# Streaming-encoder residual block: projections, convolution and FFN modulation in finer steps, first weights on another queue

## The chip, the cores and the metric

One Trainium2 chip, eight cores. Each core works on one batch item of (4096, 1024) and on nothing of the others. The metric is device time in microseconds of the slowest core. Engines are named as the profile names them: PE (TensorE, with PEld for its weight loads), DVE (VectorE), ACT (ScalarE), POOL (GpSimd), SP (SyncE, which only issues DMAs).

## The reference

One layer, two sub-layers, both on a residual x (per batch item; `c` is a conditioning vector):

```python
mod = silu(c) @ w_ada + b_ada              # 6 vectors of 1024: shift, scale, gate, twice
h = rms_norm(x, g_pre_mix) * (1 + sc_m) + sh_m
z = h @ w_in + b_in                        # 1024 -> q,k,v (512 each), glu_a, glu_b (512), 2 gates (1024)
a = chunked attention(q, k, v) @ w_attn_o  # 8 heads of 64; 64-row chunks see themselves and 8 before
u = causal_dwconv(glu_a * sigmoid(glu_b), width 31)
cb = silu(layer_norm(u)) @ w_conv_o + b_conv_o
x = x + gt_m * rms_norm((sigmoid(gate_a) * a + sigmoid(gate_b) * cb) @ w_mix_o, g_post_mix)
h = rms_norm(x, g_pre_ffn) * (1 + sc_f) + sh_f
u = causal_dwconv(h @ w_up, width 3); val, gt = split(u)    # 2816 channels each
x = x + gt_f * rms_norm((gelu(gt) * val) @ w_down, g_post_ffn)
```

## The kernel before, in words

The 4096 rows are handled in eight slices of 512 rows (`TS`), or 32 tiles of 128. Three passes follow each other, each in a block of its own with a barrier behind it. In each pass one list of steps is written out by hand (`GS`, `AS`, `CS`), and every engine runs through the same list in order, taking out of it what it has to do; waits on semaphores tie the engines together. So the order within the list is the order on each engine, and a step that waits holds back everything behind it on its engine.

**First pass** (`a_sp`, `a_pool`, `a_act`, `a_pe`, `a_dve`). The first two modulation vectors need 2048 columns of `w_ada`: eight loads of 1 MB on SP's queue, in between the first four loads of x (L330, L339), cast by DVE (L485) and multiplied by 128 one-column matmuls (L444). GpSimd's queue loads the GLU weights (L381). Per tile of x: square sum on ACT (L422), power -0.5 on POOL (L271), scaling on DVE (L492), DMA transpose on SP's queue into `hT` (L347). Per slice DVE multiplies and adds the modulation (L507), SP stores the slice to `hTs`, and PE makes the GLU channels (L459, `glu` steps), which go to `u32` through a DVE transpose and a reordering copy on POOL or ACT (L372, L374). Behind its last step POOL prepares the attention bias table (L406, L408).

**Second pass** (`b_*`, order in `att_schedule`). 256 heads (32 tiles times 8), one `sc` step each: scores on PE (L766, L769) into one of two PSUM regions, bias add and row minimum on DVE (L935), exponential on ACT (L820); every two heads one DMA transpose of the probabilities P on SP's queue (L638). `LAG` = 8 heads later `pv` multiplies with V (L785), and `at` normalises four heads at a time on DVE (L940, L944). Between the heads other steps are laid: per slice 8 `qk` and 4 `v` projections of eight matmuls each (L730, L735), whose results ACT or DVE takes from one of two PSUM banks; 32 convolution steps `cv` of 32 matmuls (L746), whose weights are built by `wb`: high parts on ACT (L809), low parts on POOL (L682) in one of two buffers, from a table loaded on POOL's queue (L665). The convolution is done in two halves of the channels' positions; each is followed by `bn` (statistics, DVE L864), `lnm`/`lnv` (mean and variance, with a power on POOL, L691), `ap` (64 normalising operations, on POOL for the first half, L696, on DVE for the second, L896), and 16 `si` steps: DVE transpose (L908), tanh on ACT (L827) into the single buffer `th`, scale on POOL (L703), product on DVE (L837). Before the first head stand all twelve projections of slice 0 with seven `cv` steps among them. The gate weights `wg` are loaded as one DMA on POOL's queue behind the last `cv` (L710), the three output weights behind the last `si` (L714).

**Third pass** (`c_*`, order in `gate_schedule`, `ffn_schedule`, `last_schedule`). First gates, combination and output projection of the mixer (L1299 to L1330), then the FFN: per slice 22 `up` units of 16 matmuls (L1364). For each half ACT writes scale and bias (L1445), DVE adds the other two taps (L1552, L1557) and the correction of the first two columns (L1562), ACT does gelu (L1393), POOL the product (L1219); four `dn` steps of 44 matmuls (L1383) of the slice before stand behind units 1 to 4. The next slice's rows are normalised in four `nrm` steps behind units 8, 11, 14 and 17 (L1533, L1536, transpose on SP's queue); at the fourth, DVE also waits for the transposes and applies the modulation to the whole slice, eight operations (L1542), and PE's first unit of the next slice waits for `n_h`.

## Time and profile before

Three runs: median 2342.02 us, lowest 2337.98, highest 2583.65. The profiled execution took 2328.54 us; its slowest core, core 1, spans 2327.0 us, the eight cores 2311.8 to 2327.0 us with granted clocks of 0.923 to 0.927.

| stretch of core 1, us | what runs | length | PE busy |
|---|---|---|---|
| 0 to 78.8 | modulation, first rows; no GLU matmul yet | 78.8 | 4.5 |
| 78.8 to 226.5 | GLU slices | 147.7 | 118.3 |
| 226.5 to 303.7 | end of the first pass, slice 0's projections, 7 `cv` | 77.2 | 35.0 |
| 303.7 to 866.8 | the 256 heads, and up to the third pass's first matmul | 563.1 | 384.1 |
| 866.8 to 1320 | gates and output projection | 453.2 | 443.7 |
| 1320 to 2327 | FFN | 1007.0 | 946.6 |

Busy time is summed over instructions that overlap with others' waiting; it shows which engine has room. The last column against the third shows where PE waits. A row of the timeline has in square brackets how long the engine had been idle before it and what ended that.

### The profile page before, as it was taken

How to read it: one execution, taken by the hardware profiler on the slowest of the kernel's cores; microseconds unless marked ns; L12 is line 12 of the kernel's file. 1: busy time of each engine (PE TensorE's matmuls, PEld its weight loads, DVE VectorE, ACT ScalarE, POOL GpSimd, SP SyncE). 2: the span in 40 equal slices, each digit the busy share in tenths (PEclk: the TensorE clock that was granted, in tenths of full speed). 3: DMA queues.
4: the chain of work that ended last, by engine and by line, in shares of the span. 5: the costliest groups of instructions: out<-in, count | busy, mean ns of one | idle time of the engine just before them, and what ended most of it. 6: DMA issues, size and time to landing. Idle time of an engine off the chain costs nothing.

```text
span 2327.0 us, 34902 instructions; the slowest of 8 cores (2311.8 to 2327.0 us)
## 1 busy us (share of the span) xinstructions
PE 1932.1 (83%) x10548; PEld 868.2 (37%) x10548; DVE 1316.7 (57%) x2640; ACT 1049.1 (45%) x1892; POOL 654.5 (28%) x754
## 2 busy tenths in 40 slices
PE   0578478658856729999998998989898989899998
PEld 0233233224422314444443433434343434344443
DVE  1566038566657924455543676565747474847573
ACT  1355366447833713333332454444536263636352
POOL 0222683835701110111100032232314131323231
PEclk9989689878977759999999999999999999999999
DMA  9994237656784897799997771212122121212111
GB/s 221 210 290 128 64 85 138 116 115 139 155 156 83 158 183 190 140 167 174 173 155 208 227 258 39 75 42 83 45 73 55 66 61 55 73 47 78 40 37 55
DMA packets 368631, 282.70 MB, mean 121 GB/s; under 512 B 294848, under 2 KB 326976, under 8 KB 364992
## 3 DMA queue, kind: packets, MB, share of 16 engines
q1 hardware_dynamic: 300400, 224.37, 36.9%
q0 software_dynamic: 68048, 56.10, 16.0%
q8 instruction: 88, 1.44, 0.3%
q14 instruction: 95, 0.78, 0.1%
HBM read 209.12 MB, written 67.63 MB: 119 GB/s over the span
## 4 chain that ended last, share of the span: by engine, by line
PE 51%; DMA 5%; DVE 3%; issue 2%; ACT 1%; SPq 0%; POOL 0%; DVEq 0%; POOLq 0%; ACTq 0%
PE ps_all L1364 23%; PE ps_all L1383 13%; PE ps_all L1299 8%; PE ps_all L1330 3%; DMA x1s<-sb_xbuf 3%; PE ps_all L1314 2%; PE ps_all L1317 2%; DMA sb_xbuf<-x 1%; DMA sb_xbuf<-sb_crep 1%; DMA sb_h2T<-sb_crep 1%; DVE sb_acc L1557 0%; DVE sb_xbuf L1542 0%; DVE sb_h2T L1542 0%; DVE sb_acc L1552 0%; ACT sb_acc L1445 0%
## 5 line engine op out<-in xcount | busy, mean ns | idle before, releaser
L820 ACT ACTIVATE sb_P<-sb_sc,sb_mn 128x640 bf16<-128x640 f32 (+4 forms) x256 | 200.6, 794 | 153.2 <-DVE sb_mn L935 123.7
L1299 PE MATMUL ps_all<-sb_hC,sb_R 128*128 128x512 bf16 x1024 | 233.1, 381 | 12.5 <-DMA sb_hC<-hTs 12.5
L1364 PE MATMUL ps_all<-sb_h2T,sb_R 128*128 128x512 bf16 x768 | 178.0, 392 | 26.0 <-DVE sb_acc L1557 17.8
L1552 DVE SCALAR_TENSOR_TENSOR sb_acc<-ps_all,sb_colv,sb_acc 128x511 f32<-128x511 f32 x236 | 170.5, 744 | 48.0 <-ACT sb_acc L1445 47.8
L935 DVE CUSTOM_DVE_ANT_1 sb_sc<-ps_all,sb_nbias 128x640 f32<-128x640 f32 x196 | 157.6, 818 | 68.6 <-ACT sb_P L820 38.8
L1364 PE MATMUL ps_all<-sb_xbuf,sb_R 128*128 128x512 bf16 x768 | 175.4, 388 | 18.1 <-DVE sb_acc L1557 11.9
L1383 PE MATMUL ps_all<-sb_R,sb_gbuf 128*128 128x512 bf16 x816 | 189.2, 379 | 0.0
L1445 ACT ACTIVATE sb_acc<-ps_all,sb_colv 128x512 f32<-128x512 f32 x236 | 183.3, 777 | 0.0
L1219 POOL TENSOR_TENSOR sb_gbuf<-sb_acc 128x512 bf16<-128x512 f32 x94 | 119.7, 1273 | 218.2 <-ACT sb_acc L1393 218.2
L730 PE MATMUL ps_all<-sb_hB,sb_wqkv 128*128 128x512 bf16 x512 | 144.5, 434 | 32.9 <-DMA sb_hB<-hTs 25.6
L1441 ACT ACTIVATE sb_tail<-ps_all 128x2 f32<-128x2 f32 x352 | 60.8, 173 | 230.6 <-PE ps_all L1364 212.7
L1557 DVE SCALAR_TENSOR_TENSOR sb_acc<-ps_all,sb_colv,sb_acc 128x510 f32<-128x510 f32 x236 | 164.7, 740 | 0.0
L682 POOL TENSOR_TENSOR sb_R<-sb_stg,sb_R 32x512 bf16<-32x512 f32 x128 | 147.1, 1149 | 51.6 <-ACT sb_R L809 44.8
L1406 ACT ACTIVATE sb_gbuf<-ps_all,sb_dv 128x512 f32<-128x512 f32 x128 | 81.2, 685 | 166.8 <-PE ps_all L1299 166.8
L459 PE MATMUL ps_all<-sb_hT,sb_wglu 128*128 128x512 bf16 x512 | 118.3, 394 | 45.3 <-DVE sb_hT L507 45.3
L1299 PEld LDWEIGHTS ps_all<-sb_hC,sb_R 128*128 128x128 bf16 x1024 | 100.1, 98 | 133.8 <-issue 15.5
L766 PE MATMUL ps_all<-sb_KT,sb_QT 64*128 64x512 bf16 (+3 forms) x224 | 75.2, 336 | 90.0 <-DVE sb_mn L935 88.9
L1457 ACT ACTIVATE sb_junk<-ps_all 128x1024 bf16<-128x1024 f32 x32 | 32.8, 1025 | 259.5 <-PE ps_all L1383 259.5
L785 PE MATMUL ps_all<-sb_V,sb_PT 128*128 128x65 bf16 x1200 | 88.6, 209 | 49.5 <-DMA sb_PT<-sb_P 49.3
L1568 DVE TENSOR_SCALAR sb_nst<-sb_nst 128x1 f32<-128x1 f32 x32 | 4.9, 154 | 219.8 <-ACT sb_junk L1457 219.8
L1364 PEld LDWEIGHTS ps_all<-sb_h2T,sb_R 128*128 128x128 bf16 x768 | 76.1, 100 | 125.9 <-issue 42.9
L1364 PEld LDWEIGHTS ps_all<-sb_xbuf,sb_R 128*128 128x128 bf16 x768 | 75.9, 100 | 115.4 <-issue 30.4
(170 smaller groups left out, 3439.8 us busy)
## 6 DMA issues: line engine op xcount, KB each, us to landing
sb_rbuf<-x1s SPq DMA_DIRECT2D x64, 512.0 KB, 3.5
sb_xa<-x SPq DMA_DIRECT2D x32, 512.0 KB, 5.4
sb_xbuf<-x SPq DMA_DIRECT2D x32, 512.0 KB, 5.3
x1s<-sb_xbuf SPq DMA_DIRECT2D x32, 512.0 KB, 9.3
out<-sb_rbuf SPq DMA_DIRECT2D x32, 512.0 KB, 2.7
wupb<-w_up POOLq DMA_DIRECT2D x16, 704.0 KB, 13.1
sb_R<-w_ada SPq DMA_DIRECT2D x8, 1024.0 KB, 18.6
hTs<-sb_hT SPq DMA_DIRECT2D x8, 1024.0 KB, 6.5
```

The lines of the kernel that those rows point to most:

```text
L459: mm = pe.matmul(bank(2 * (u % 3) + half), lhsT=wglu[:, dc, half * 512 + i * 128:half * 512 + (i + 1) * 128], rhs=hT[s % 3][:, dc, :], sta ...
L682: o = pool.tensor_tensor(out=W[m % 2][r, :, 2:4, 32 * g:32 * g + 32], in0=stg[m % 2][r, :, :].rearrange("p g (t n) -> p g t n", t=2), in1= ...
L730: mm = pe.matmul(pb, lhsT=wqkv[:, dc, b * 128:(b + 1) * 128], rhs=hB[a % 2][:, dc, :], start=(dc == 0), stop=(dc == 7))
L820: act.activation(out=P[m % NP][:, (b % 2) * w:(b % 2 + 1) * w], in_=sc[n % NSC][:, 0:n1 + n2], func=AF.Exp, scale=-1.0, bias=mn[:, b:b + 1 ...
L935: dve.tensor_tensor_reduce(out=dst, in0=src, in1=table, op0=ALU.add, op1=ALU.min, scale=1.0, scalar=first, accum_out=low).then_inc(*S_dve. ...
L1219: pool.tensor_tensor(out=pr[n % NPR], in0=a[:, 1, :], in1=a[:, 0, :], op=ALU.mult).then_inc(*pr_pool.tick(n))
L1299: mm = pe.matmul(bank(2 * (n % 2) + half), lhsT=wg[:, dc, half * D + b * 128:half * D + (b + 1) * 128], rhs=hC[a % 2][:, dc, :], start=(dc ...
L1364: mm = pe.matmul(bank(2 * (n % 2) + half), lhsT=wup[c][:, dc, half, :], rhs=h2T[mt % 2][:, dc, :], start=(dc == 0), stop=(dc == 7))
L1383: mm = pe.matmul(bank(4 + 2 * (c % 2) + half), lhsT=pr[(22 * mt + cc) % NPR][:, c * 128:(c + 1) * 128], rhs=wdn[cc][:, half * 512:(half + ...
L1445: act.activation(out=a[:, half, :], in_=bank(2 * (n % 2) + half), func=AF.Identity, scale=w2, bias=b).then_inc(*up_act.tick(n, half))
L1552: dve.scalar_tensor_tensor(out=a[:, half, 1:TS], in0=bank(2 * (n % 2) + half)[:, 0:TS - 1], scalar=w[half][1], in1=a[:, half, 1:TS], op0=A ...
L1557: dve.scalar_tensor_tensor(out=a[:, half, 2:TS], in0=bank(2 * (n % 2) + half)[:, 0:TS - 2], scalar=w[half][0], in1=a[:, half, 2:TS], op0=A ...
```

## The change

First pass: `w_ada` comes in 16 loads of contiguous 4 KB rows (one 128-row chunk, 1024 columns) on POOL's queue, GLU weights in four loads behind them; x and transposes have SP's queue to themselves. The casts stand in four groups of four behind the rows' steps 1, 3, 5 and 7; the modulation's matmuls accumulate over eight PSUM banks. The bias table is prepared at row step 26 instead of behind the last step. `hB0`, the first slice for the second pass, and the staging table for the convolution weights share memory with the x buffers; they are loaded, and the first two weight sets built, in the first pass.

Second pass: projections and `cv` are cut into halves (`qk`/`q2`, `v`/`v2`/`ve`, `cv`/`c2`/`ce`), each placed at a position counted in heads. Before the first head stand slice 0's projections with five `cv`, over four PSUM banks. `at` stands one head later. `bn` has 16 steps, `ap` is split evenly between POOL and DVE in both halves, `si` steps stand 1.2 heads apart. `wg` is loaded in eight parts 7 heads apart, the output weights in four, 4 heads apart, from head 234 on.

Third pass: `nrm` stands behind units 6, 9, 12 and 15, and the modulation is a step of its own, `md`, two operations behind each of the units 18 to 21.

```diff
+    at = []
+    for t in range(1, NS):
+        proj = [("qk", t, c) for c in (4, 5, 6, 7, 0, 1, 2, 3)] + [("v", t, i) for i in range(4)]
+        for n, u in enumerate(proj):
+            g = 32 * (t - 1) + 0.3 + 2.5 * n
+            at += [(g, u), (g + 1, ("q2",) + u[1:] if u[0] == "qk" else ("v2",) + u[1:])]
+            if u[0] == "v":
+                at.append((g + 2, ("ve",) + u[1:]))
+    def step(m, g):
+        p, q = m // 16, m % 16
+        at.extend([(g, ("cv", p, q)), (g + 1, ("c2", p, q)), (g + 2, ("ce", p, q))])
+        if m + 2 < 32:
+            at.append((g + 1.5, ("wb", (m + 2) // 16, (m + 2) % 16)))
+    for m in range(5, 16):
+        step(m, 0.6 + 4.2 * (m - 5))
+    for m in range(16, 32):
+        step(m, 106.6 + 3.9 * (m - 16))
+    for p, g in ((0, 47.5), (1, 170.5)):
+        at += [(g + 1.5 * k, ("bn", p, k)) for k in range(16)]
+        at += [(g + 25, ("lnm", p, 0)), (g + 27, ("lnv", p, 0))]
+        for k in range(4):
+            at += [(g + 35 + 5 * k + i, ("ap", p, 4 * k + i)) for i in range(4)]
+            at += [(g + 40.2 + 5 * k + 1.2 * i, ("si", p, 4 * k + i)) for i in range(4)]
+    at += [(172 + 7 * i, ("ld", i, 0)) for i in range(8)] + [(234 + 4 * i, ("ld", 8 + i, 0)) for i in range(4)]
...
+    proj = [("qk", 0, c) for c in (4, 5, 6, 7, 0, 1, 2, 3)] + [("v", 0, i) for i in range(4)]
+    for n, u in enumerate(proj):
+        if u[0] == "qk":
+            order += [u, ("q2",) + u[1:]]
+        else:
+            order += [u, ("v2",) + u[1:], ("ve",) + u[1:]]
+        if n % 2 == 1 and n < 10:
+            order += [("cv", 0, m), ("c2", 0, m), ("ce", 0, m), ("wb", 0, m + 2)]
...
+    for n in range(256):
         order.append(("sc", n // 8, n % 8))
+        if n >= LAG:
+            m = n - LAG
+            order.append(("pv", m // 8, m % 8))
+            if m % 4 == 0 and m:
+                order.append(("at", (m - 1) // 8, (m - 1) % 8 // 4))
+        while at and at[0][0] < n + 1:
+            order.append(at.pop(0)[1])
...
+def bank_uses():
+    table, last, n = {}, {}, 0
+    uses = [u for u in AS if u[0] in ("qk", "v", "cv", "lnm")]
+    first = AS.index(("sc", 0, 0))
+    for u in uses:
+        i = (0, 4, 1, 6)[n % 4] if AS.index(u) < first else n % 2
+        n += 1
+        table[u] = (i, last.get(i))
+        last[i] = u
+    return table
...
-            if s + 1 < NS and c in (8, 11, 14, 17):
-                order.append(("nrm", s + 1, (c - 8) // 3))
+            if s + 1 < NS and c in (6, 9, 12, 15):
+                order.append(("nrm", s + 1, (c - 6) // 3))
+            if s + 1 < NS and c >= 18:
+                order.append(("md", s + 1, c - 18))
...
+        if u[:2] == ("comb", NS - 1) and u[2] == 7:
+            order += [("md", 0, i) for i in range(4)]
...
+            x01 = hB0[:].rearrange("p c n -> p (c n)").bitcast(F32)
+            xa = [x01[:, 0:D], x01[:, D:2 * D], stgb[:].rearrange("p a g n -> p (a g n)"), sb(p0, "xa", [128, D], F32)[:]]
...
-                    for h in (2 * n, 2 * n + 1):
-                        if h >= 6:
-                            sp.wait_ge(*wab_dve.at(h - 6))
-                        sp.dma_start(out=waf[h % 6], in_=wada_v[:, :, h * 256:(h + 1) * 256]).then_inc(*l_wada[n].tick(h))
...
-                for h in range(2):
-                    for half in range(2):
-                        o = half * 512 + h * 256
-                        pool.dma_start(out=wglu[:, :, o:o + 256],
-                                       in_=win_v[:, :, 1536 + o:1792 + o]).then_inc(*l_glu[h].tick(half))
+                for h in range(16):
+                    o = h // 8 * D
+                    pool.dma_start(out=waf[h], in_=wada_v[:, h % 8, o:o + D]).then_inc(*l_wada[h // 4].tick(h))
+                for i in range(4):
+                    pool.dma_start(out=wglu[:, 2 * i:2 * i + 2, :],
+                                   in_=win_v[:, 2 * i:2 * i + 2, 1536:2560]).then_inc(*l_glu.tick(i))
...
+                        if n == 26:
+                            pool.wait_ge(*l_nb.at(0))
+                            pool.wait_ge(*l_far.at(0))
+                            pool.tensor_scalar(out=nbias[:, 0, :], in0=nbias[:, 0, :], scalar1=-1.0, scalar2=None, op0=ALU.mult)
+                            for h in range(8):
+                                o = pool.tensor_scalar(out=nbias[:, 1 + h, :], in0=nbias[:, 1 + h, :], scalar1=farb[:, h:h + 1],
+                                                       scalar2=-1.0, op0=ALU.subtract, op1=ALU.mult)
+                            o.then_inc(*nb_pool.tick(0))
+                            pool.wait_ge(*nb_pool.at(0))
...
+                            pool.wait_ge(*wab_dve.at(15))
+                            for i in range(4):
+                                pool.dma_start(out=wqkv[:, 2 * i:2 * i + 2, :],
+                                               in_=win_v[:, 2 * i:2 * i + 2, 0:1536]).then_inc(*l_qkv.tick(i))
...
+                        if n == NB - 6:
+                            pool.wait_ge(*a_xn.at(NB - 1))
+                            pool.wait_ge(*a_sq.at(NB - 1))
+                            pool.wait_ge(*s_hT[0].at(0))
+                            pool.dma_start(out=hB0[:], in_=hT_d[0]).then_inc(*l_hB[0].tick(0))
+                            for m in range(2):
+                                load_stage(pool, m)
...
                 reorder(NB - 1, 1, pool)
+                pool.wait_ge(*u_pool.at(NB - 1))
+                for m in range(2):
+                    build_low(pool, m)
+                pool.wait_ge(*wb_pool.at(1))
+                for m in (2, 3):
+                    load_stage(pool, m)
...
+                act.wait_ge(*z_pool.at(0))
+                for m in range(2):
+                    build_high(act, m)
...
-                for h in range(8):
+                for h in range(16):
+                    dc, half = h % 8, h // 8
                     pe.wait_ge(*wab_dve.at(h))
-                    for oc in range(2):
-                        col = 3584 + h * 2 + oc
-                        for dc in range(8):
-                            mm = pe.matmul(psum[:, col:col + 1], lhsT=wab[h][:, dc, oc * 128:(oc + 1) * 128],
-                                           rhs=cactb[:, dc:dc + 1], start=(dc == 0), stop=(dc == 7))
+                    for oc in range(8):
+                        mm = pe.matmul(bank(oc)[:, half:half + 1], lhsT=wab[h][:, oc * 128:(oc + 1) * 128],
+                                       rhs=cactb[:, dc:dc + 1], start=(dc == 0), stop=(dc == 7))
...
-                        if n < 4:
-                            for h in (2 * n, 2 * n + 1):
-                                dve.wait_ge(*l_wada[n].at(2 * n + 1))
-                                dve.tensor_copy(out=wab[h], in_=waf[h % 6]).then_inc(*wab_dve.tick(h))
...
+                        if n < 8 and n % 2:
+                            for h in range(2 * n - 2, 2 * n + 2):
+                                dve.wait_ge(*l_wada[n // 2].at(2 * n + 1))
+                                dve.tensor_copy(out=wab[h], in_=waf[h]).then_inc(*wab_dve.tick(h))
...
+                        for dc in range(0, 4) if k == "qk" else range(4, 8):
                             mm = pe.matmul(pb, lhsT=wqkv[:, dc, b * 128:(b + 1) * 128], rhs=hB[a % 2][:, dc, :],
                                            start=(dc == 0), stop=(dc == 7))
-                        mm.then_inc(*qk_pe.tick(a, b))
-                    elif k == "v":
-                        for dc in range(8):
+                        if k == "q2":
+                            mm.then_inc(*qk_pe.tick(a, b))
...
+                    elif k == "ap" and b % 4 < 2:
+                        for i in range(4 * b, 4 * b + 4):
...
-                        pool.dma_start(out=wg, in_=win_v[:, :, 2560:4608]).then_inc(*l_wg.tick(0))
...
+                    elif k == "ld":
+                        if a == 0:
+                            pool.wait_ge(*cv_pe.at(1, 15))
+                        if a == 8:
+                            pool.wait_ge(*si_tr.at(31))
+                        if a < 8:
+                            pool.dma_start(out=wg[:, a, :], in_=win_v[:, a, 2560:4608]).then_inc(*l_wg.tick(a))
+                        elif a < 10:
+                            t, src = ((wao, wao_d), (wco, wco_d))[a - 8]
                             pool.dma_start(out=t, in_=src.rearrange("(c p) n -> p c n", p=128)).then_inc(
-                                *l_wo[i].tick(0))
+                                *l_wo[a - 8].tick(0))
+                        else:
+                            h = slice(4 * (a - 10), 4 * (a - 10) + 4)
+                            pool.dma_start(out=wmo[:, h, :],
+                                           in_=wmo_d.rearrange("(c p) n -> p c n", p=128)[:, h, :]).then_inc(
+                                *l_wo[2].tick(a - 10))
...
+                    elif k == "ap" and b % 4 >= 2:
...
+                    elif k == "md":
+                        if c == 0:
                             for s in range(4):
                                 dve.wait_ge(*n_tr.at(mt, s))
-                            for dc in range(8):
-                                o = dve.tensor_scalar(out=h2T[mt % 2][:, dc, :], in0=h2T[mt % 2][:, dc, :],
-                                                      scalar1=modc[:, A2 + dc:A2 + dc + 1],
-                                                      scalar2=modc[:, B2 + dc:B2 + dc + 1], op0=ALU.mult, op1=ALU.add)
-                            o.then_inc(*n_h.tick(mt, c))
+                        for dc in (2 * c, 2 * c + 1):
+                            o = dve.tensor_scalar(out=h2T[mt % 2][:, dc, :], in0=h2T[mt % 2][:, dc, :],
+                                                  scalar1=modc[:, A2 + dc:A2 + dc + 1],
+                                                  scalar2=modc[:, B2 + dc:B2 + dc + 1], op0=ALU.mult, op1=ALU.add)
+                        o.then_inc(*n_h.tick(mt, c))
```

## Rows read from the trace of the kernel before

**Rows 1.** Stretches: length, busy PE PEld DVE ACT POOL, PEclk, DMA share, GB/s
```profile
0.00:78.80 78.80, 4.54 (x128) 4.12 (x129) 20.12 (x43) 10.71 (x18) 8.40 (x17) 1.00 1.08 232
78.80:226.50 147.70, 118.25 (x512) 51.18 (x512) 95.14 (x166) 79.43 (x125) 38.42 (x45) 0.91 0.85 211
```
**Rows 2.** The same: heads 0-31, 32-63, 128-159, 224-255 of the second pass
```profile
303.70:371.00 67.30, 53.68 (x496) 27.36 (x496) 33.15 (x124) 46.50 (x81) 51.38 (x52) 0.87 0.43 97
371.00:427.00 56.00, 45.70 (x299) 18.80 (x297) 45.45 (x158) 30.34 (x41) 13.82 (x6) 0.88 0.72 136
...
576.30:636.30 60.00, 51.07 (x616) 27.07 (x612) 40.72 (x93) 51.70 (x77) 46.47 (x46) 1.00 0.77 162
...
783.60:828.70 45.10, 32.85 (x230) 13.88 (x230) 38.54 (x97) 32.30 (x40) 8.56 (x11) 0.50 0.91 163
```
**Rows 3.** Timeline (start, length, line, operation, idle before), first pass
```profile
59.90 2.36 DVE L485 CAST sb_R<-sb_R 128x2048 bf16<-128x2048 f32 x2 [4.16 <-DMA sb_R<-w_ada]
...
126.25 15.58 PE L459 MATMUL ps_all<-sb_hT,sb_wglu 128*128 128x512 bf16 x64 [16.21 <-DVE sb_hT L507]
```
**Rows 4.** Timeline from the first pass into the second
```profile
231.88 10.69 POOL L408 TENSOR_SCALAR sb_nbias<-sb_nbias,sb_farb 128x320 f32<-128x320 f32 x8
...
252.12 5.43 PE L730 MATMUL ps_all<-sb_hB,sb_wqkv 128*128 128x512 bf16 x16 [25.60 <-DMA sb_hB<-hTs]
...
265.24 1.86 PE L746 MATMUL ps_all<-sb_R 128*128 128x64 bf16 x32 [7.69 <-POOL sb_R L682]
```
**Rows 5.** Timeline: building of convolution weights, and one projection
```profile
290.07 4.77 POOL L682 TENSOR_TENSOR sb_R<-sb_stg,sb_R 32x512 bf16<-32x512 f32 x4
...
296.02 4.77 POOL L682 TENSOR_TENSOR sb_R<-sb_stg,sb_R 32x512 bf16<-32x512 f32 x4
...
441.93 1.89 PE L730 MATMUL ps_all<-sb_hB,sb_wqkv 128*128 128x512 bf16 x8
```
**Rows 6.** Timeline: LayerNorm and swish steps on GpSimd and VectorE
```profile
439.33 39.52 POOL L696 TENSOR_SCALAR sb_R<-sb_R,sb_ln 128x128 f32<-128x128 f32 x51
...
479.70 0.69 DVE L837 SCALAR_TENSOR_TENSOR sb_uT<-sb_th,sb_yv 128x512 bf16<-128x512 f32 x1 [29.42 <-POOL sb_yv L703]
...
480.49 0.82 ACT L827 ACTIVATE sb_th<-sb_yv,sb_dv 128x512 f32<-128x512 f32 x1 [29.80 <-DVE sb_uT L837]
...
482.43 0.65 DVE L837 SCALAR_TENSOR_TENSOR sb_uT<-sb_th,sb_yv 128x512 bf16<-128x512 f32 x1
...
723.39 2.14 DVE L896 TENSOR_SCALAR sb_R<-sb_R,sb_ln 128x128 f32<-128x128 f32 x8 [7.65 <-POOL sb_ln L691]
```
**Rows 7.** DMA issues (issuer, count, KB each, us from issue to landing)
```profile
sb_R<-w_in POOLq DMA_DIRECT2D x1, 4096.0 KB, 27.5
```
**Rows 8.** Timeline: TensorE behind late transposes of P
```profile
670.63 0.43 PE L785 MATMUL ps_all<-sb_V,sb_PT 128*128 128x65 bf16 x5 [20.60 <-DMA sb_PT<-sb_P]
...
848.76 0.71 PE L785 MATMUL ps_all<-sb_V,sb_PT 128*128 128x65 bf16 x10 [20.62 <-DMA sb_PT<-sb_P]
```
**Rows 9.** One line: ns min/median/max, first and last start
```profile
L492 DVE TENSOR_SCALAR sb_xn<-sb_xa,sb_ast x32: 752/754/7887, 29.3 to 202.2; 128x1024 bf16<-128x1024 f32 x32
```
**Rows 10.** Timeline: GpSimd copy, VectorE operation starting inside it
```profile
139.27 1.05 POOL L372 COPY sb_R<-sb_ut 128x512 bf16<-128x512 bf16 x1
139.49 1.39 DVE L492 TENSOR_SCALAR sb_xn<-sb_xa,sb_ast 128x1024 bf16<-128x1024 f32 x1 [0.86 <-POOL sb_ast L271]
```
**Rows 11.** Timeline: a slice border of the FFN (seven such)
```profile
1528.21 0.15 DVE L1562 TENSOR_TENSOR sb_acc<-sb_acc,sb_corr 128x4 f32<-128x4 f32 x1
...
1536.75 2.67 DVE L1542 TENSOR_SCALAR sb_h2T<-sb_h2T,sb_modc 128x512 bf16<-128x512 bf16 x8 [3.21 <-DMA sb_h2T<-sb_crep]
...
1541.54 9.29 PE L1364 MATMUL ps_all<-sb_xbuf,sb_R 128*128 128x512 bf16 x32 [5.93 <-DVE sb_GP L1557]
```
**Rows 12.** Chain of waits: the unit whose weights are read before that border
```profile
1525.09 3.63 PE ps_all L1364 x16
```
**Rows 13.** Busy time just behind that border, columns as in Rows 1
```profile
1541.00:1545.00 4.00, 3.46 (x9) 1.29 (x10) 3.82 (x8) 0.63 (x1) 1.27 (x1) 0.50 0.00 0
```

242 lines of the change are left out of this document (95 added, 147 removed).

## The prediction

> **What bounds the kernel now.** I read the busy time by stretch first: up to 78.8 us TensorE waits for the modulation while the DMA engines are full (share 1.08, 232 GB/s), and in the GLU stretch it is busy 118 of 148 us [rows 1]. The second pass is the loose part: no engine is full in any stretch; heads 32-63 take 56.0 us with VectorE at 45.5, heads 128-159 take 60.0 with TensorE and ScalarE at 51 and 52 [rows 2]. The timeline shows why: the engines wait for each other in list order, with some long stops [rows 6, 8]. The FFN is bound by TensorE, except for one stop at each of seven slice borders [rows 11]. All sums are made against the profiled 2328.5 us; the median of the runs is 13.5 us more, and I add that at the end.
>
> **First pass, start.** The eight loads of w_ada in 1 KB pieces on SP's queue delay x and the transposes; the last cast ends at 62.3 [rows 3], the first GLU matmul comes at 78.8. After: 8.4 MB of w_ada and 2.1 MB written of GLU weights lie in one queue, 10.5 MB; at 232 GB/s [rows 1] that is 45 us from 2 us on, and the 16.5 us from the last cast to the first GLU matmul, spent on row tiles 4 to 7 and the modulation, I leave behind it: 63. Gain 16. Bounds: if x and transposes get on in between, those 16 us shrink and the gain is 28; if transposes stand still until GpSimd's loads have landed, and with them SP's queue, it is 4. I stay between, since behind the 4 MB gate load a transpose did stand still: issued in the middle of its 27.5 us, TensorE lay idle 20.6 [rows 7, 8]. The casts (16 of half the size), the matmuls (128 as before) and the 20 DMA issues of GpSimd cost nothing; the loads cover them. The Trainium skill, "DMA: Bandwidth & Descriptors", section on queues, rings and completion order, says that each DMA engine serves its queues in turn, packet by packet; by that alone SP's work would get on beside GpSimd's, and the gain would be the 28. The row of the gate load speaks against it.
>
> **First pass, rest.** The 16.2 us of idle ahead of slice 2 [rows 3] fall into the load of the q, k, v weights; in rows three times as long I take 4 of them off (0 to 8). The bias table, 11.7 us of GpSimd (1.0 and 10.7 [rows 4]), moves into row step 26. Behind it GpSimd owes VectorE the power of tile 27, about 9 us late; VectorE's queue has the GLU products of slice 5 and the modulation of slice 6 behind that, and TensorE reached slice 6 only 2 us after its modulation was done. It catches up little: cost 8.5 (0 to 10). At the end stand now two weight builds of 4.8 us and two loads' issue instead of the table's 11.7, so the barrier falls as before.
>
> **Start of the second pass.** TensorE waited until 252.1 for the slice's load and until 265.2 for the first weights [rows 4]; both are there now at 244.0. Two projections (1.9 each [rows 5]) bring cv 0 through at 250; the third weight set follows by ScalarE and GpSimd at 257.6, and GpSimd then makes one every 5.95 us (from 290.07 to 296.02 [rows 5]), which lets cv 4 end at 270.4. Two V projections behind it: first head at 274.2 instead of 303.7. Gain 29.5 (24 to 32; the table of PSUM banks removes waits of at most 2 us).
>
> **The heads.** 557.5 us lie between the first head and the end of the pass at 861.2. By the new positions:
> - Heads 0-46 hold 11 cv. 11 builds of 5.95 are 65.5; stretches with nine builds (53.6) took 67.3 and 60.0 [rows 2], a factor of 1.19: 78.
> - Heads 47-86: projections and bn. VectorE's 45.45 us per 32 heads are 1.42 a head; it was busy 81% [rows 2]. Half steps let a head wait for TensorE for 0.95 us instead of 1.9, so I take 90%: 1.58 a head, 63.
> - Heads 87-105: 16 swish steps. th is one buffer, so each goes round tanh, GpSimd, product: 480.49 to 483.08, 2.6 us [rows 6]; with 0.8 for a head's own operation ahead of it 3.4, by 16: 55 (the spacing of 1.2 heads asks for less).
> - Heads 106-169: 16 cv; 60.0 per 32 [rows 2] is 1.88 a head, with half steps 1.75: 112. ScalarE (51.7 per 32) forbids under 103.
> - Heads 170-209 and 210-229 repeat 63 and 55.
> - Head 230 to the end: 26 heads at 1.15 are 30, bounded by the transposes' DMA (share 0.91 at 1.41 a head [rows 2]); the output weights write as much as the gate weights, 27.5 us of DMA [rows 7]: 57.
>
> Sum 483. Against it stand the stops that go: 29.4 behind 51 normalising operations of GpSimd, 19.9 and part of 20.6 behind weight loads, 7.7 behind the power [rows 6, 8], 78 together; the 483 give about 74 back, so this counts hardly any pace won by the halves.
>
> **Port between VectorE and GpSimd.** Both now normalise at once. No row shows that pair. Nearest: a VectorE scaling that takes 0.75 took 1.39 when it began inside a GpSimd copy, and once 7.9 [rows 9, 10]. VectorE's 8 operations took 2.14 [rows 6]; if each waits for GpSimd's 0.78 (39.52 over 51), the 64 cost 50 more; if none overlap, nothing. GpSimd runs ahead of the heads and overlaps about half the groups, and not all of a wait is on the path: 15. Heads 498: gain 59.5. The Trainium skill, "SBUF — State Buffer", section on who interferes with whom, speaks against this split: VectorE in its two-port modes and GpSimd hold one port pair exclusively, and whoever comes second is blocked for the whole instruction. By that rule to the full the sum would be 35 us worse.
>
> **FFN.** At a border TensorE stood 5.93 us, since VectorE waited 3.21 for the transpose and then spent 2.67 [rows 11]. Now the transposes are long done. But n_h comes from the last md, behind the taps of unit 21: those end 3.3 us after TensorE's unit (1525.1 to 1528.4 [rows 11, 12]), plus 0.67 for two operations: TensorE stands 4.0. Seven borders: 13.5. Behind each stop the clock was 0.50, 1.2 instead of 2.4 GHz [rows 13]; it may vanish with a shorter stop, I count 1.5 in all. Gain 15 (5 to 29). VectorE needs 2.8 of each unit's 3.5 us, so md's 0.67 does not push it over. What stands in the gate stage is untouched.
>
> Sum: 16 + 4 - 8.5 + 29.5 + 59.5 + 15 = 115.5. From 2328.5: 2213; from the median 2342.0: **2226**.
>
> **Rivals.** (1) The halves work as balance: each stretch goes at its busiest engine's pace, 70, 60, 42, 108, 60, 42 and, with loads hidden, 43 us: 425, without port waits. For it: no engine is full today. Against: ScalarE, TensorE and VectorE are all near it. 73 less: 2153.
> (2) TensorE's clock. In heads 224-255 it was 0.50 throughout, unnoticed, as there was little for it to do [rows 2]. If it stays at 1.2 GHz under the bn and swish stretches, 45.70 busy at 0.88 become 80 per 32 heads, 2.5 a head, 75 us more over 80 heads; a full engine wins the clock back, so half: 2264.
> (3) Little happens: the first loads hold SP's queue (no 20), the heads keep 1.88 where cv run, spread loads stop a transpose each, and VectorE pays the port in full. 20 + 8 + 10 + 35: 2299, within the resolution.
> (4) Slower: the swish loop. At heads 87-105 and 210-229 GpSimd has normalising groups of four (3.1 us) between swish steps; VectorE's product waits for GpSimd's scale, and heads queue behind it. If each loop meets two groups, 9.6 us instead of 3.4, 32 loops add 198: 2425. It decides from 7.0 us a loop for no gain. Against: there are only eight groups per half beside 16 loops, and half of them run before the first.
>
> **How the numbers follow.** Forecast 0.55, (1) 0.20, (2) 0.17, (3) 0.05, (4) 0.03. Faster by over 2% (about what a measurement here tells from no change), below 2295: forecast, (1) and nearly all of (2), 0.90; within 0.07; slower 0.03. The range, 2155 to 2275, takes in the forecast with its bounds, (1) and the most of (2); outside lie (3), (4) and the tails.
>
> **What would show it.** Right: first GLU matmul near 63, a TensorE stop of about 8 us ahead of slice 6, first head 30 us nearer to the last GLU matmul, no wait over 10 us on P's transposes, borders of 4 us instead of 5.9. Wrong: heads 47-86 over 1.75 us each, swish steps over 5 us apart, VectorE's normalising above 0.6 us each, a first GLU matmul after 72, or GpSimd's power behind the bias table off TensorE's path.

## The result, and the profile after

The changed kernel takes 2315.4 us against 2340 before: a ratio of 0.989, 95% interval 0.987 to 0.992. It is 1% faster, not the 5% of the forecast, and 40 us outside its range; to a change within 2% the prediction gave 0.07. (The medians of all runs, 2315 and 2506, cannot be set against each other: some executions of either program run with a lowered clock, and the ratio leaves those out.) The profiled execution took 2315.37, its span 2313.8 (core 3). The size of the gain is not sharp: the 2340 rests on two executions (2338 and 2342), the profiled one of the kernel before took 2328.5, and by the medians of the spans in the two profiles, 2320.4 and 2307.1, the gain is 13 us instead of 25. The stretches below explain those 13.

To see where the time went, one core is not enough: the slowest core before was core 1, after it is core 3. So I took a few marks from the trace of all eight cores and the median over the cores of each stretch between them. "Heads" are counted by ScalarE's exponentials (L820 before, L880 after).

```
stretch, us (median of 8 cores)           before   after   gain   forecast gain
start to first GLU matmul                   77.5    74.9    2.6        16
GLU slices 0 and 1                          46.7    53.0   -6.3         4   (slice 1's start to slice 2's: 29.0, 34.9)
GLU slices 2 to 4                           55.9    55.8    0.1         -
slice 5's start to slice 6's                16.1    26.0   -9.9        -8.5
slices 6 and 7                              29.4    30.3   -0.9         -
last GLU matmul to first head               79.1    53.5   25.6        29.5
heads 0-46                                  82.0    92.2  -10.2      (to 78)
heads 46-87                                 96.3    66.6   29.7      (to 63)
heads 87-106                                36.6    50.0  -13.4      (to 55)
heads 106-170                              141.0   144.9   -3.9      (to 112)
heads 170-210                               87.2    67.4   19.8      (to 63)
heads 210-230                               31.4    59.4  -28.0      (to 55)
head 230 to the third pass                  74.9    68.3    6.6      (to 57 + 6)
third pass to first "up" matmul            460.3   462.7   -2.4         0
"up" matmuls                               958.3   952.5    5.8        15
```

Medians of stretches need not add up to the median of the whole.

Busy time by stretch of the changed kernel (columns as in [rows 1]): the first two stretches, then heads 0 to 31, 128 to 143 and 144 to 159.

```profile
0.00:75.10 75.10, 5.64 (x129) 4.79 (x130) 20.94 (x51) 10.68 (x18) 16.16 (x33) 1.00 1.03 248
75.10:240.70 165.60, 119.78 (x512) 51.29 (x512) 94.99 (x166) 79.19 (x125) 52.76 (x58) 0.87 0.78 195
294.00:358.40 64.40, 51.93 (x444) 23.92 (x445) 32.49 (x120) 42.01 (x74) 42.92 (x44) 0.84 0.47 100
558.00:592.30 34.30, 26.27 (x286) 13.12 (x282) 18.61 (x44) 25.60 (x38) 20.63 (x20) 0.95 0.82 160
592.30:627.10 34.80, 28.53 (x291) 13.80 (x292) 20.14 (x46) 23.71 (x35) 21.25 (x21) 0.90 0.66 122
```

Against [rows 1] the first stretch is hardly shorter and the second 18 us longer with the same TensorE work. Against [rows 2], heads 128 to 159 take 69 us instead of 60, with every engine less busy than before: the half steps made no engine fuller. Five readings explain most of this.

**The start.** Timeline of SP's queue: start, length of the issue, operation.

```profile
17.35 16.65 SPq L392 DMA_TRANSPOSE sb_hT<-sb_xn  x1
34.75 14.97 SPq L392 DMA_TRANSPOSE sb_hT<-sb_xn  x1
...
89.75 17.57 SPq L392 DMA_TRANSPOSE sb_hT<-sb_xn  x1
```

One transpose kept SP's queue for 15 to 18 us while GpSimd's loads ran, against 1.2 to 1.7 us when nothing else does. How they share is in the DMA view of 18 to 33 us, and of 90 to 107 us, beside the load of the q, k, v weights (queue: packets, MB, share of the 16 engines):

```profile
q0 software_dynamic: 1103, 4.01, 91.4%
q1 hardware_dynamic: 1040, 0.40, 10.5%
...
q0 software_dynamic: 852, 2.47, 94.0%
q1 hardware_dynamic: 788, 0.20, 8.8%
```

The transposes did not stand still. Of GpSimd's queue (q0) and SP's (q1) as many packets went through, one for one; but q0's had 4 or 3 KB and q1's 256 bytes. A 128 x 1024 tile in bf16 is 1024 such packets, 64 for each engine, and 64 turns of 0.25 us are the 16 us (16.65 over 64 is 0.26). The kernel before fits in: beside its q, k, v load, written in rows of 1 KB, two transposes took 10.3 and 9.1 us.

```profile
93.30 10.32 SPq L347 DMA_TRANSPOSE sb_hT<-sb_xn  x1
...
104.90 9.14 SPq L347 DMA_TRANSPOSE sb_hT<-sb_xn  x1
```

**Slice 2 and slice 6.** TensorE's timeline of the first pass, and what was ahead of slice 6:

```profile
75.09 15.58 PE L525 MATMUL ps_all<-sb_hT,sb_wglu 128*128 128x512 bf16 x64 [3.95 <-DVE sb_hT L575]
92.52 13.97 PE L525 MATMUL ps_all<-sb_hT,sb_wglu 128*128 128x512 bf16 x64 [1.85 <-DVE sb_hT L575]
128.56 16.15 PE L525 MATMUL ps_all<-sb_hT,sb_wglu 128*128 128x512 bf16 x64 [22.06 <-DVE sb_hT L575]
...
187.54 10.86 POOL L442 TENSOR_SCALAR sb_nbias<-sb_nbias,sb_farb 128x320 f32<-128x320 f32 x8
198.61 0.57 POOL L284 TENSOR_TENSOR sb_ast<-sb_ast,sb_mhalf 128x1 f32<-128x1 f32 x1 [0.21 <-POOL sb_nbias L442]
199.35 1.36 DVE L554 TENSOR_SCALAR sb_xn<-sb_xa,sb_ast 128x1024 bf16<-128x1024 f32 x1 [10.67 <-POOL sb_ast L284]
...
210.32 16.23 PE L525 MATMUL ps_all<-sb_hT,sb_wglu 128*128 128x512 bf16 x64 [12.00 <-DVE sb_hT L575]
```

The 16.2 us of idle ahead of slice 2 [rows 3] became 22.1 us. VectorE's timeline shows what ended it, after the change and (second fence) before:

```profile
113.93 6.96 POOL L450 MEMSET sb_R<- 128x4096 bf16 x2
...
114.16 7.88 DVE L554 TENSOR_SCALAR sb_xn<-sb_hB,sb_ast 128x1024 bf16<-128x1024 f32 x1 [0.87 <-POOL sb_ast L284]
...
125.64 2.66 DVE L575 TENSOR_SCALAR sb_hT<-sb_hT,sb_modc 128x512 bf16<-128x512 bf16 x8
```
```profile
123.31 2.67 DVE L507 TENSOR_SCALAR sb_hT<-sb_hT,sb_modc 128x512 bf16<-128x512 bf16 x8 [1.68 <-DMA sb_hT<-sb_xn]
```

Before, slice 2's modulation starts 0.1 us after the slice's last transpose has landed, on all eight cores. After, that transpose lands no later (some 120 us in the median, both times), but the modulation starts 5.2 to 6.1 us behind it. In between stands the scaling of tile 12. It takes 7.88 us instead of 0.75, since GpSimd clears the two buffers of convolution weights beside it, and it starts late: x of tile 12 waited in SP's queue behind the transpose of 17.6 us. One scaling of this length lies in the first pass of every core in every profile of this document; before the change it was over before the last transpose. No run moves the memsets.

The bias table did what the forecast said: the power of tile 27 behind it, VectorE idle for 10.7 us, TensorE for 12.0.

**Banks.** What TensorE waited for while heads 106 to 170 ran (sum, times, longest):

```profile
PE ps_all L790 <- ACT sb_QT L863: 6.8, 2, 4.5
PE ps_all L797 <- DVE sb_V L907: 5.7, 4, 2.1
PE ps_all L790 <- ACT sb_KT L866: 5.3, 4, 2.0
PE ps_all L790 <- DVE sb_R L915: 5.2, 4, 1.9
```

Each is a first matmul of a projection or convolution step that waits until the bank of another one is evicted. Before, such waits came to a few us.

**Spread loads that are not spread.** GpSimd's issues of the gate weights (L765) and output weights (L768, L772), and what came of the latter:

```profile
639.61 2.17 POOL L765 DMA_DIRECT2D sb_R<-w_in  x4 [8.38 <-PE ps_all L811]
...
775.43 0.82 POOL L768 DMA_DIRECT2D sb_R<-w_attn_o  x1
...
776.99 1.50 POOL L772 DMA_DIRECT2D sb_R<-w_mix_o  x2
...
787.24 23.40 SPq L701 DMA_TRANSPOSE sb_PT<-sb_P  x3
803.84 0.43 PE L851 MATMUL ps_all<-sb_V,sb_PT 128*128 128x65 bf16 x5 [19.49 <-DMA sb_PT<-sb_P]
```

The list puts seven and four heads between these loads, but nothing ties GpSimd to the heads: four gate loads left within 2 us, all output loads within 3, and the second stop of [rows 8] is there again with 19.5 us. The first, near head 170, did shrink: 16.5 to 21.4 us on the eight cores before, 3.7 to 8.0 on seven of them now and under 3 on one.

**The feed-forward borders.** TensorE's timeline at the second of them, with a stop in the first slice that was not there before (in a second fence the four us behind the border, columns as in [rows 1]):

```profile
1380.92 3.61 PE L1422 MATMUL ps_all<-sb_h2T,sb_aC 128*128 128x512 bf16 x16 [3.55 <-DVE sb_GP L1616]
...
1540.88 4.42 PE L1422 MATMUL ps_all<-sb_h2T,sb_R 128*128 128x512 bf16 x10 [4.12 <-DVE sb_h2T L1601]
```
```profile
1541.00:1545.00 4.00, 4.00 (x10) 1.32 (x9) 0.00 (x0) 0.39 (x2) 0.74 (x5) 0.50 0.00 0
```

The border's stop is 4.12 us instead of 5.93 [rows 11], but still a clock of 0.50, 1.2 GHz, behind it, as in [rows 13].

In the third pass TensorE of core 3 stood 13.85 and 4.3 us for residual rows. On the core that the profile before shows, core 1, it stood 3.3 and 5.0 us there, but the other seven had 9 to 15; by stops of over 2.5 us the medians of the eight cores are 13 us before and 15 after. On core 3 GpSimd issued the second conversion of w_down at 1208.66 and SP the load of x at 1209.05; before, on core 1, SP came first (1226.06 against 1226.25).

```profile
1208.66 0.57 POOL L1302 DMA_DIRECT2D wdnb<-w_down  x1
...
1209.05 0.33 SPq L1183 DMA_DIRECT2D sb_xbuf<-x  x1
```

Over the eight cores this stretch lost 2.4 us. I did not test it; the runs below have 460 to 463 us there without any edit to it, so the 2.4 us are within their scatter.

### The profile page after: what moved, and what is told of

It reads as the page before. It is cut to its first block, busy times and chain, and to the rows that moved or that the text cites. A ratio compares the mean times of both kernels' runs of the same rounds, so it can differ in the third digit from the quotient of the medians.

```text
span 2313.8 us, 35004 instructions; the slowest of 8 cores (2296.6 to 2313.8 us)
## 1 busy us (share of the span) xinstructions
PE 1947.6 (84%) x10548; PEld 862.2 (37%) x10548; DVE 1323.6 (57%) x2648; ACT 1048.1 (45%) x1892; POOL 672.5 (29%) x779
## 4 chain that ended last, share of the span: by engine, by line
PE 50%; DMA 5%; DVE 4%; issue 3%; SPq 1%; ACT 1%; POOL 0%; DVEq 0%; ACTq 0%; POOLq 0%
PE ps_all L1422 21%; PE ps_all L1441 13%; PE ps_all L1357 8%; DMA x1s<-sb_xbuf 4%; PE ps_all L1388 3%; PE ps_all L1372 2%; PE ps_all L1375 2%; DVE sb_acc L1616 1%; DVE sb_acc L1611 1%; SPq L1227 1%; DVE sb_xbuf L1601 0%; DVE sb_h2T L1601 0%; DMA sb_xbuf<-sb_crep 0%; DVE sb_GP L1616 0%; DMA sb_rbuf<-x1s 0%
## 5 line engine op out<-in xcount | busy, mean ns | idle before, releaser
L880 ACT ACTIVATE sb_P<-sb_sc,sb_mn 128x640 bf16<-128x640 f32 (+4 forms) x256 | 199.9, 792 | 175.9 <-DVE sb_mn L993 129.2
L1357 PE MATMUL ps_all<-sb_hC,sb_R 128*128 128x512 bf16 x1024 | 234.6, 383 | 13.2 <-DMA sb_hC<-hTs 13.2
L790 PE MATMUL ps_all<-sb_hB,sb_wqkv 128*128 128x512 bf16 x512 | 151.6, 429 | 43.8 <-PEq L592 20.5
L1277 POOL TENSOR_TENSOR sb_gbuf<-sb_acc 128x512 bf16<-128x512 f32 x94 | 119.7, 1273 | 213.9 <-ACT sb_acc L1451 213.9
L317 POOL TENSOR_TENSOR sb_R<-sb_stgb,sb_R 32x512 bf16<-32x512 f32 x128 | 147.1, 1149 | 82.3 <-ACT sb_R L308 76.2
L1464 ACT ACTIVATE sb_gbuf<-ps_all,sb_dv 128x512 f32<-128x512 f32 x128 | 80.9, 683 | 164.2 <-PE ps_all L1357 164.2
L832 PE MATMUL ps_all<-sb_KT,sb_QT 64*128 64x512 bf16 (+3 forms) x224 | 77.4, 346 | 55.2 <-DVE sb_mn L993 54.9
L284 POOL TENSOR_TENSOR sb_cst<-sb_cst,sb_mhalf 128x1 f32<-128x1 f32 x32 | 17.8, 557 | 348.5 <-DVE sb_cst L1548 348.5
```

The costliest lines, as they stand in the source:

```text
L317: o = pool.tensor_tensor(out=W[m % 2][r, :, 2:4, 32 * g:32 * g + 32], in0=stg[m % 2][r, :, :].rearrange("p g (t n) -> p g t n", t=2), in1= ...
L790: mm = pe.matmul(pb, lhsT=wqkv[:, dc, b * 128:(b + 1) * 128], rhs=hB[a % 2][:, dc, :], start=(dc == 0), stop=(dc == 7))
L880: act.activation(out=P[m % NP][:, (b % 2) * w:(b % 2 + 1) * w], in_=sc[n % NSC][:, 0:n1 + n2], func=AF.Exp, scale=-1.0, bias=mn[:, b:b + 1 ...
L1277: pool.tensor_tensor(out=pr[n % NPR], in0=a[:, 1, :], in1=a[:, 0, :], op=ALU.mult).then_inc(*pr_pool.tick(n))
L1357: mm = pe.matmul(bank(2 * (n % 2) + half), lhsT=wg[:, dc, half * D + b * 128:half * D + (b + 1) * 128], rhs=hC[a % 2][:, dc, :], start=(dc ...
```

## The experiments

All ratios are to the kernel before, on the same chip. Stretches are medians of eight cores as above. First passes of the same code differ by some 4 us between runs (slice 2 starts at 124.9 to 129.2 in the runs that left it alone), so small differences are read from the stretch that was edited. The expectations count with 126.8 for the changed kernel's start of slice 2 and 33.8 for the stretch from slice 1's start to it; over all eight cores these are 128.2 and 34.9. "Head 170" below is the stretch from the exponential of head 169 to that of head 170.

**1. Evictions at once.** Half steps stay; V and convolution evictions move up behind the second half.

```diff
-                at.append((g + 2, ("ve",) + u[1:]))
+                at.append((g + 1.001, ("ve",) + u[1:]))
-        at.extend([(g, ("cv", p, q)), (g + 1, ("c2", p, q)), (g + 2, ("ce", p, q))])
+        at.extend([(g, ("cv", p, q)), (g + 1, ("c2", p, q)), (g + 1.001, ("ce", p, q))])
```

> The changed kernel with one edit: the eviction of a V projection or a convolution step stands right behind the second half of its matmuls in the list, no longer one head later. Theory A (a unit now holds one of the two free PSUM banks for three heads, and TensorE waits for the bank): from head 106 to head 170 some 125 us instead of 144.9, heads 0 to 46 some 85 instead of 92.2, in all about 2288 us instead of 2315.4. Rival B (cutting the steps in halves costs by itself, the bank is only where it shows, and the wait moves from TensorE to VectorE): less than 5 us on the whole, 2310 to 2315.

Measured: ratio 0.986 (0.982 to 0.990), median span 2289.7 against 2307.1. Heads 0 to 46: 82.7 (from 92.2), as theory A had it. Heads 106 to 170: 140.4, only 4.5 less, where theory A had 125. But this hides two things that cancel: heads 106 to 169 went from 142.0 to 128.8, and head 170 from 0.8 to 11.6, since there TensorE now stands 8 to 11 us for transposes of P behind the gate loads. What is left of bank waits ahead of it are waits for ScalarE's evictions, which were at once already (TensorE's waits from 505 to 628 us of this kernel):

```profile
PE ps_all L811 <- ACT sb_QT L863: 5.1, 2, 2.6
PE ps_all L790 <- ACT sb_KT L866: 4.3, 4, 2.0
PE ps_all L790 <- ACT sb_QT L863: 2.8, 1, 2.8
```

**2. Full steps.** The same places in the list, `g + 0.001` for the second half and `g + 0.002` for the eviction.

> The changed kernel, with the two halves of each projection and convolution step together again and the eviction right behind; positions in the list as they are. Theory A (banks held too long): heads 106 to 170 back to the pace before, 1.87 a head, 120 us instead of 144.9, heads 0 to 46 at 80 to 85 instead of 92.2; about the same as with the eviction alone moved, 2285. Rival B (the halves themselves cost): as here 2285, but the run with only the eviction moved stays near 2312. Rival C (the pace is set by the density of the steps, neither halves nor banks): nothing changes, 2310 to 2320.

Measured: 0.985 (0.981 to 0.989), median span 2287.0. Heads 0 to 46: 80.9. Heads 106 to 170: 131.2, of which head 170 takes 9.9; the 63 ahead of it take 121.4, where the kernel before took 119.7. Heads 170 to 210: 70.2 against 63.6 in experiment 1, so there the halves pay. TensorE's waits from 505 to 628 us of this kernel:

```profile
PE ps_all L832 <- DVE sb_mn L993: 7.7, 11, 2.0
PE ps_all L790 <- ACT sb_KT L866: 2.5, 2, 1.7
PE ps_all L790 <- ACT sb_QT L863: 2.4, 3, 1.4
```

Beside convolution half steps cost 7.4 us more even with their evictions at once (128.8 against 121.4), so B has a share. Two more runs ask why.

**3. ScalarE's build in two pieces**, on top of experiment 1.

```diff
-            at.append((g + 1.5, ("wb", (m + 2) // 16, (m + 2) % 16)))
+            at.extend([(g + 1.5, ("w1", (m + 2) // 16, (m + 2) % 16)), (g + 2.5, ("wb", (m + 2) // 16, (m + 2) % 16))])
```

> The run with evictions at once and half steps, in which ScalarE's part of a convolution weight (four copies, 2.53 us in one piece) is cut into two and two, the second pair a head later. Theory (in heads 106 to 170 what is left of the loss is TensorE waiting for the eviction of a projection that stands in ScalarE's list behind the build): 133 us instead of 140.4 between heads 106 and 170, heads 0 to 46 unchanged or 2 us less, 2290 against 2297 in fast runs. Rival (halves cost by TensorE's own order, whatever ScalarE does): 139 to 142; or GpSimd, which now starts a head later, makes it 145 and more.

Measured: 0.986 (0.984 to 0.988), heads 106 to 170 in 139.5, and without head 170 127.5 instead of 128.8. The theory falls: the 2.5 us block on ScalarE is not what TensorE waits behind.

**4. Only convolution steps in halves**, projections whole, evictions at once.

> The changed kernel, with projections in full steps, convolution steps in halves a head apart, and evictions right behind. Theory A (a half step holds one of two banks across a head, and with both kinds cut both banks are held when the next unit comes; with only one kind cut there is a free one): heads 106 to 170 at 130 to 134 us, near the 131.2 of full steps, TensorE's waits for ScalarE's evictions below 6 us against 14.9. Rival B (each cut of a convolution step costs by itself in TensorE's order): 137 to 141, near the 140.4 of halves everywhere. Whole kernel 2290 to 2297 by A, 2297 to 2305 by B.

Measured: 0.985 (0.982 to 0.987), heads 106 to 170 in 130.5; TensorE's waits for ScalarE's evictions fall to about 8 us per core (14.9 with both kinds cut; B expected no fall, A one to below 6). Theory A holds in the main: a half step keeps one of two free banks across a head, and when both kinds are cut, the third unit finds both taken. Cutting convolution steps alone costs 1.3 us. Heads 170 to 210 take 73.8: without cut projections the gain there is gone.

The stop near head 170 blurs these sums, so here are the stretches beside it (us, medians of the eight cores):

```
                                    heads 106-169: length, TensorE waits in all,   head 170   heads
                                      for ScalarE's, for VectorE's evictions                  174-210
kernel before                       119.7    17.5     4.8     0.0                    20.8      80.2
changed kernel                      142.0    30.5    14.7    15.5                     0.8      57.1
1, evictions at once                128.8    21.6    18.1     1.2                    11.6      56.9
3, and the build in two pieces      127.5    19.6    13.8     0.0                    11.5      57.0
4, only convolution in halves       122.7    18.2     9.2     1.3                     7.1      63.9
2, full steps                       121.4    14.8     5.8     0.0                     9.9      62.9
```

Of the 20.6 us between the changed kernel and full steps in heads 106 to 169, 13.2 are the late evictions and 6.1 the cut projections beside cut convolution steps. The same cut of the projections pays 6 to 7 us in heads 174 to 210.

**5. Halves only beside LayerNorm and swish.** The cut below shows the projections; convolution steps are whole everywhere, and evictions follow at once.

```diff
+            h = 1 if 46 < g < 104 or 169 < g < 208 else 0.001
-            at += [(g, u), (g + 1, ("q2",) + u[1:] if u[0] == "qk" else ("v2",) + u[1:])]
+            at += [(g, u), (g + h, ("q2",) + u[1:] if u[0] == "qk" else ("v2",) + u[1:])]
```

> The changed kernel, with half steps only where no convolution step runs (heads 46 to 103 and 169 to 207), full steps elsewhere, evictions right behind. Theory (halves pay where the other engines have no 2.5 us block, and cost where ScalarE's build of a convolution weight, 2.53 us in one piece, stands ahead of the eviction that TensorE waits for): heads 46 to 87 at 66.6 as with halves instead of 69.5 with full steps, 170 to 210 at 64 instead of 70, the rest as with full steps: 6 to 9 us less than full steps everywhere, 2288 against 2297 in fast runs. Rival (the stretches are not independent, a gain in one is a later wait in the next): within 2 us of full steps.

Measured: 0.978 (0.975 to 0.981, so 2% is likely but not certain), median span 2270.2. Heads 170 to 210: 64.4, as expected; 106 to 170: 128.3. Heads 46 to 87 took 70.2, no better than full steps: that half of the expectation missed, and I have no cause for it (the changed kernel's own code takes 66.6 to 68.3 there in the other runs). Of the 17 us against experiment 2, 5 are a shorter first pass and 2 a shorter gate stage, which the edit doesn't touch; 8.7 lie in the second pass, inside the 6 to 9 expected.

**6. The bias table spread** over row steps 20 to 28, one operation each.

> The changed kernel, with the nine operations of the bias table spread over row steps 20 to 28 of the first pass, one behind each power, instead of all in step 26. Theory A (the block of 11.7 us held up the power of tile 27, and so slice 6): from the start of slice 5 to the start of slice 6 17 us instead of 26.0, and the first pass ends 8 to 9 us earlier: 2306. Rival B (what is late at slice 6 is the transposes or the loads, not the power): 25 us stay, 2315. Rival C (each operation delays its own tile's power by 1.2 us and nine tiles hand the delay on): the slices 4 to 7 start 1 us later each, gain 4 or less.

Measured: slice 5's start to slice 6's 16.7 us instead of 26.0, end of the first pass 231.4 instead of 240.2, median span 2296.9. Theory A. The ratio of the timed runs, 0.9895 (0.987 to 0.992), doesn't resolve 9 us from the changed kernel's own 0.989; the stretch does.

**7. w_ada on SP's queue again**, in the new pieces.

> The changed kernel, with the sixteen w_ada loads issued by SP between the loads of x, as before the change, but in their new 4 KB pieces. Theory T (a transpose beside another queue's load takes a turn per packet, 64 small packets on each DMA engine, so 15 to 17 us each while GpSimd's queue moves 4 KB packets): in one queue the transposes come behind all 8.4 MB instead, the first GLU matmul at 76 to 80 us against 74.9, the rest of the kernel unchanged: 2313 to 2322. Rival (GpSimd's queue was the wrong place for these loads, SP's the right one, the pieces of 4 KB alone would have gained the 16 us): first GLU matmul at 63 to 68, 2303 to 2308.

Measured: first GLU matmul at 77.4, kernel 0.992 (0.990 to 0.994). Theory T; neither queue is right by itself.

**8. w_ada in 1 KB packets.** Each load now takes 256 columns of four chunks.

> The changed kernel, with the sixteen w_ada loads on GpSimd's queue cut by columns, four chunks of weights by 256 columns each, so that their packets are 1 KB and no longer 4 KB; the bytes and the number of loads stay. Theory T (each DMA engine takes one packet of SP's queue, then one of GpSimd's; a transpose is 64 packets of 256 bytes on each engine, so its time is 64 turns): the transposes of tiles 1 to 3 take 5 to 6 us each instead of 16.7, 15.0 and 6.6; the first GLU matmul comes at 60 to 64 us instead of 74.9; the third slice waits for the q, k, v load as before, so some of it is given back there: whole kernel 2303 to 2312. Rival (transposes stand still while GpSimd's queue is loaded, whatever the packets): 74.9 stays, 2315.

Measured: 73.2 for the first GLU matmul. The test didn't happen: the packets kept 4 KB, as the DMA view of 20 to 30 us shows (3.06 MB in 838 packets, 3.7 KB each), and the transposes took 15.2 and 14.8 us.

```profile
q0 software_dynamic: 838, 3.06, 95.6%
```

**9. q, k, v weights by columns**, where the cut does change the packets.

```diff
-                                pool.dma_start(out=wqkv[:, 2 * i:2 * i + 2, :],
-                                               in_=win_v[:, 2 * i:2 * i + 2, 0:1536]).then_inc(*l_qkv.tick(i))
+                                pool.dma_start(out=wqkv[:, :, 384 * i:384 * i + 384],
+                                               in_=win_v[:, :, 384 * i:384 * i + 384]).then_inc(*l_qkv.tick(i))
```

> The changed kernel, with the four q, k, v loads cut by columns (384 each) instead of by rows, so that a packet is 768 bytes instead of 3 KB. Theory T (turns): the transpose beside that load takes 7 to 8 us (64 turns of 80 and 31 ns) instead of 17.6, and from slice 1's start to slice 2's 24 to 28 us go by instead of 33.8; gain 6 to 10, 2306 to 2309. Rival (the bytes of the load count, not the packets; 4.2 MB more have to go through either way, and more packets only cost more): 33.8 or more, 2315 to 2320.

Measured: the transposes beside the load, and the packets of 90 to 97 us (1085 for 0.82 MB, some 760 bytes each):

```profile
89.39 7.83 SPq L392 DMA_TRANSPOSE sb_hT<-sb_xn  x1
...
109.12 7.38 SPq L392 DMA_TRANSPOSE sb_hT<-sb_xn  x1
```
```profile
q0 software_dynamic: 1085, 0.82, 92.5%
q1 hardware_dynamic: 834, 0.21, 33.7%
```

7.4 to 7.8 us each, as the turns had it, instead of 17.6, though here the turns are not strictly one for one (1085 packets to 834). From slice 1's start to slice 2's 31.9 us: better than 34.9, but not the 24 to 28 expected, since three transposes now lie beside the load instead of one, and the last of them lands no earlier (some 121 us in the median). What came back is the scaling of tile 12: it starts at 101.5 to 105.6 us and is over in time, and the modulation again starts 0.1 us after the last transpose. Median span 2292.7; of its 14 us only 3 are in the edited stretch, the rest is scattered.

**10 and 11. The casts of w_ada earlier, then the first modulation too.** First, four casts behind each of tiles 0 to 3. Second, VectorE also takes the modulation of slice 0 ahead of tiles 4 to 7.

```diff
-                        if n < 8 and n % 2:
-                            for h in range(2 * n - 2, 2 * n + 2):
+                        if n < 4:
+                            for h in range(4 * n, 4 * n + 4):
... (the wait in the loop follows suit)
-                for k, s, i in GS:
+                for k, s, i in GS[:4] + [("mod", 0, 0)] + GS[4:8] + GS[9:]:
```

> The changed kernel, with VectorE's casts of w_ada four behind each of the tiles 0 to 3, no longer behind tiles 1, 3, 5 and 7. Theory (the casts stood in VectorE's list behind tiles 5 and 7, whose x came late since SP's queue hung in the transposes; the weights themselves had landed at 45 to 50): the modulation of slice 0 no longer waits for tiles 4 to 7, first GLU matmul at 62 to 66 instead of 74.9, bounded by the transposes of tiles 2 and 3 (issued until 57.8). Rival (the weights land late, about 68): 74 to 76. In either case the third slice's start at 126.8 moves by less, as the q, k, v load is in its way: whole kernel 2305 to 2315.

> The changed kernel, with the casts of w_ada four behind each of tiles 0 to 3 and, on VectorE, the modulation of slice 0 ahead of tiles 4 to 7. Theory (with early casts alone 70.1, since the modulation stood behind tile 7, whose x came when SP's queue was through the slow transposes): first GLU matmul at 60 to 64, bounded by the transpose of tile 3, issued until about 57, and the last GLU weights, landed at about 60. Slice 2 then starts 3 to 8 us earlier than 126.8. Whole kernel 2304 to 2311. Rival (tiles 4 to 7, now later on VectorE, hold the transposes and loads behind them): slice 1 waits instead, no gain beyond early casts, 2310.

Measured: first GLU matmul at 70.1 with the casts alone, outside the 62 to 66 expected, since the modulation still stood behind tile 7; 64.4 with both. The last casts in the changed kernel, then VectorE's and TensorE's timeline of the second run:

```profile
68.16 2.49 DVE L559 CAST sb_R<-sb_wqkv 128x1024 bf16<-128x1024 f32 x4
```

```profile
47.32 0.17 DVE L570 COPY sb_modc<-sb_modT 128x8 f32<-128x8 f32 x1
61.42 2.67 DVE L575 TENSOR_SCALAR sb_hT<-sb_hT,sb_modc 128x512 bf16<-128x512 bf16 x8 [13.93 <-DMA sb_hT<-sb_xn]
...
64.73 15.06 PE L525 MATMUL ps_all<-sb_hT,sb_wglu 128*128 128x512 bf16 x62 [17.87 <-DVE sb_hT L575]
```

The modulation's vectors are there at 47.5; in the changed kernel they came at 71.6, since the last casts stood in VectorE's list behind tiles 5 and 7, whose x hung behind the slow transposes. But slice 2 starts at 124.7 instead of 128.2: 10.5 us won at the start are 3.5 once slice 2 has waited for the q, k, v load, the transposes beside it and the scaling of tile 12 (its modulation starts 4.5 to 6.2 us after its last transpose here too). Kernel 0.991 both times.

**12. Modulation one unit earlier** in the feed-forward list.

```diff
-            if s + 1 < NS and c >= 18:
-                order.append(("md", s + 1, c - 18))
+            if s + 1 < NS and 17 <= c <= 20:
+                order.append(("md", s + 1, c - 17))
```

> The changed kernel, with the four modulation steps of a feed-forward slice behind units 17 to 20 instead of 18 to 21. Theory A (at a border TensorE waits 4.1 us for the last modulation step, which stands in VectorE's list behind the taps of unit 21; the clock then lies at half for 4 to 5 us because TensorE stood): the stops at the seven borders go to under 1 us and the granted clock behind them stays at 1.0, so that a slice takes 115 to 117 us instead of 122.1: 35 to 45 us in all, 2272 to 2280. Rival B (the stop is the taps and PSUM banks of the border's units, the modulation only the label; it stays at 3 to 4 us): 2310 to 2316. Rival C (the stop goes, the slow clock comes anyway at the border, as the load of TensorE changes there): 118 us a slice, gain 28.

Measured: 0.976 (0.974 to 0.978), "up" matmuls 913.0 us instead of 952.5. A border, and the clock behind it:

```profile
1644.56 7.07 PE L1422 MATMUL ps_all<-sb_xbuf,sb_R 128*128 128x512 bf16 x32 [0.67 <-DVE sb_xbuf L1601]
```
```profile
1645.00:1649.00 4.00, 4.00 (x20) 1.85 (x19) 2.86 (x5) 1.91 (x5) 2.70 (x9) 1.00 0.02 4
```

Theory A: 39.5 us for moving four entries of the list by one place. The stop falls to 0.67 us and the clock stays at 1.00, 2.4 GHz; in four us TensorE does 20 matmuls instead of 10. The seven stops themselves are 24 of the 39.5 (seven times 4.12 less 0.67); the other 15, some 2 us a border, come with the clock.

**13. The feed-forward part alone**, on the kernel before.

> The kernel before, with the feed-forward part of the change alone: row steps at units 6, 9, 12, 15, modulation in four steps behind units 18 to 21. Theory (as in the changed kernel: the stop at each border 4.1 instead of 5.9 us, a slice 1.0 to 1.5 us shorter, and a new stop of 3 to 6 us in the first slice, where the earlier row step meets the loads of w_down): the feed-forward pass 5 to 6 us shorter, 2332 to 2334 in fast runs against 2338, a ratio of 0.997 to 0.998. Rival (the 7 us that the gate pass and the first slice lost belong to the other parts of the change): 8 to 13 us shorter.

Measured: 0.997 (0.993 to 1.002), not resolved; by the trace "up" matmuls 951.3 instead of 958.3, third pass unchanged (460.1), and a stop of 4.1 us in the first slice at 1388. So the new stop belongs to this part; the 2.4 us of the gate stage don't show here.

**14. All together**: 5, 6, 9, 10, 11 and 12, and the row steps of the first feed-forward slice at units 8, 11, 13, 15.

> The changed kernel with what the runs before favoured put together: half steps only beside LayerNorm and swish of heads 46 to 103 and 169 to 207, evictions at once, bias table spread over nine row steps, q, k, v weights loaded by columns, casts of w_ada behind tiles 0 to 3 and the modulation of slice 0 ahead of tile 4, feed-forward modulation steps behind units 17 to 20, and the row steps of the first feed-forward slice at units 8, 11, 13, 15. If the gains add up (34 for the second pass, 9 for the table, 3 for the loads, 5 to 8 for the start, 40 for the borders if theory A of the run with the early modulation holds, 3 for the first slice): 2215 to 2230. If the first pass's gains overlap (each is bounded by the q, k, v load): 2225 to 2240. If the border's stop stays: 2255 to 2270.

Measured: 2225.6 us, ratio 0.955 (0.954 to 0.957): 4.5% faster than the kernel before and, by the two ratios, 3.5% faster than the changed one. Its median span is 2214.7, 92 us under the changed kernel's, and the parts add up as in the first of the three cases.

**15. The same, with the loads tied to the heads.**

```diff
+                        n = 172 + 7 * a if a < 8 else 234 + 4 * (a - 8)
+                        pool.wait_ge(*S_pe.at(n - 1))
```

> The combined kernel, with one thing added: ahead of each gate and output weight load GpSimd waits until TensorE has made the scores of the head at whose place in the list the load stands (172, 179, ..., 221 and 234, 238, 242, 246). Theory (the loads were never spread, GpSimd ran ahead and issued four and four in a row; a load of 0.5 MB alone is 8 turns of a DMA engine, so a transpose beside it is late by 3 us at most): the stop of about 10 us near head 169 goes, and the transposes of P there take under 4 us each; of the 18 us at the output weights little goes, as they lie close together and the DMA engines are full there: 8 to 14 us in all, 2212 to 2218 against 2225.6. Rival (heads 170 to 230 are full on the DMA side, the same bytes cost the same later): within 3 us of 2225.

Measured: 0.958 (0.955 to 0.962), no better. GpSimd's issues are spread now:

```profile
607.48 0.58 POOL L767 DMA_DIRECT2D sb_R<-w_in  x1 [12.80 <-PE ps_all L837]
...
625.92 0.53 POOL L767 DMA_DIRECT2D sb_R<-w_in  x1 [17.87 <-PE ps_all L837]
```

The stop at head 170 went (106 to 170 in 119.0 instead of 130.1), and came back as 7.1 us in heads 170 to 210 and 7.2 from head 230 on. The rival holds: the same bytes cost the same later. That this is so because the same packets take their turns ahead of the transposes wherever they are put is my reading; no run varies it.

## Why the prediction was wrong, point by point

Forecast 115.5 us of gain, measured 25 in the timed runs and 13 in the medians of the spans.

- **Start, 16 forecast, 2.6 measured.** The step "spent on row tiles 4 to 7 and the modulation, I leave behind it" failed: the tail did not come behind the end of the loads at a fixed distance. Transposes slowed to 15 us each held x, x held tiles 5 and 7, and those held casts whose weights had long landed. Reordering alone gave 64.4, near the 63. My lower bound was 4. The sentence on the Trainium skill, "DMA: Bandwidth & Descriptors", section on queues, rings and completion order, drew the wrong conclusion from a right rule: queues do take turns packet by packet (1103 to 1040 here), and just that starves a queue of 256-byte packets beside one of 4 KB. "The row of the gate load speaks against it" was a misreading: in that stop, from 651 to 667 us, the DMA view of the kernel before has 740 packets of one queue and 735 of the other.
- **Idle ahead of slice 2, 4 forecast, -5.9 measured.** "In rows three times as long I take 4 of them off" had the sign wrong. Longer rows are longer turns: the slice's last transpose landed no earlier, and the one of 17.6 us held x of tile 12, so that the 7.88 us scaling beside the memsets fell behind the transposes and ahead of the modulation. Rows of 768 bytes gave 3.0 back in experiment 9. The bound of 0 to 8 left out a loss.
- **Bias table, -8.5 forecast, -9.9 measured, and shown** by experiment 6. The right step.
- **First head, 29.5 forecast, 25.6 measured**, inside the bounds.
- **Heads, 59.5 forecast, nothing measured.** Some 8 us of it were never there to win: the 557.5 us and the stops were those of the profiled core 1, the median core took 549 for the same. Of the sections, 87-105, 170-209 and 210-229 came within 5 us, 46-86 within 4, and the last took 68.3 for 63. Heads 0-46 took 92.2 for 78, heads 106-169 144.9 for 112: "with half steps 1.75" was the failed step. PSUM banks have no term in the heads, and at their start only "the table of PSUM banks removes waits of at most 2 us"; they were the new wait. Experiments 1, 2 and 4 put 10 us of heads 0-46 on late evictions, and of heads 106-169 13 on late evictions and 6 on both kinds of halves. Full steps run there at 1.93 a head, 123 for the 64 heads, so 11 us more were my hope for the halves.
- **Loads spread.** "19.9 and part of 20.6 behind weight loads" go: the one near head 170 mostly did (4.65 us at 656 on core 3), though the loads weren't spread, and 8 to 11 us of it are back as soon as the heads ahead run faster (experiment 1); the one behind the output weights did not (19.5 at 804). By experiment 15 spreading them would not have helped. I read the list as times; GpSimd's own waits set its times.
- **Port, 15 forecast, about 2 measured.** VectorE's and GpSimd's normalising operations mostly kept their pace side by side (ns, min/median/max):

```profile
L956 DVE TENSOR_SCALAR sb_R<-sb_R,sb_ln x64: 330/341/896, 449.2 to 759.2; 128x128 f32<-128x128 f32 x64
```
```profile
L744 POOL TENSOR_SCALAR sb_R<-sb_R,sb_ln x64: 776/788/1319, 444.9 to 756.1; 128x128 f32<-128x128 f32 x64
```

  Over the eight cores 301 of VectorE's 512 operations overlap one of GpSimd's; 110 of these take over 0.40 us, up to 0.94, the others stay at 0.33 to 0.40. Above 0.34 that is 1.8 us per core, where a wait for each would have cost 50.

  So by this trace the exclusive lock of the Trainium skill's page "SBUF — State Buffer", section on who interferes with whom, did not hold up two in three of this pair's overlapping operations. It agrees with the row scalings, 1.36 to 1.40 us beside a GpSimd copy as in [rows 10], and 7.88 beside the two memsets.
- **Feed-forward, 15 forecast, 5.8 measured.** The stop was right to 0.1 us (4.1 for 4.0); the seven stops gave 12.7 of 13.5. Left out was that row steps two units earlier meet the loads of w_down (3.6 us at 1381); the first slice got 1.7 us longer and the last one 1.4, where the six between got 0.8 to 2.2 shorter each. And the 1.5 for a recovering clock didn't come: the clock fell behind a stop of 4.1 us as behind one of 5.9. That it stays up when the stop is gone was worth 39.5 us, one list place away.
- **The rivals.** Number (3), "little happens", at 2299 was the nearest, and I gave it 0.05. Its first two clauses came true, and heads beside convolution were slower still. (2) didn't come: heads 46 to 87 took 1.62 us each, not 2.5, though the clock was low beside the swish steps. Nor did (4): swish products lie 2.7 to 5.0 us apart, not 7 or more.

## What to carry to other kernels

Count a transpose beside a bulk load in packets, not bytes: its 64 packets per engine each wait for one of the neighbour's, so rows made longer for a faster load slow it (7.5 us beside 768 bytes, 9 to 10 beside 1 KB, 15 to 18 beside 3 and 4 KB). When a step is cut in halves for balance, count how long each PSUM bank is held and how many are free, before counting engines. And where a stop of a few microseconds recurs in a stretch bound by TensorE, try first to remove it altogether: here the first 1.8 us of a stop gave 6 to 7 us in all and the last 3.5 gave 39.5.

## What the runs showed of the hardware that I had not expected

- Two queues on the same DMA engines go nearly one packet for one packet, whatever their sizes: 1103 to 1040 with 4 KB beside 256 bytes, 852 to 788 with 3 KB, 1085 to 834 with 768 bytes; the transposes took 16.7, 17.6 and 7.5 us. It isn't in proportion to the neighbour's bytes: the 3 KB packets slow no less than the 4 KB ones.
- A load cut into pieces of 1 KB, four to a partition, still went in packets of 4 KB on GpSimd's queue (838 packets for 3.06 MB), while the cut by columns with conversion to bf16 gave packets of some 760 bytes.
- TensorE's clock: half behind stops of 4.12 us, full behind one of 0.67 us.
- VectorE and GpSimd did 128x128 operations in f32 side by side at medians of 341 and 788 ns, with 110 of 301 overlapping ones slowed, by 0.6 us at most; VectorE's row scaling, 0.75 us alone, took 1.36 to 1.40 beside a GpSimd copy and 7.88 beside two memsets of 3.5 us.
